# The state-space mixer's scan over 32 blocks: one pass over all 64 groups in place of two passes over 32 groups each

**Profile.** One profiled execution on the slowest core, in us unless ns is written; L12 is line 12 of the kernel. 1 busy time (PEld: TensorE's weight loads), 2 busy tenths in 40 slices (PEclk: granted clock), 3 DMA queues, 4 the chain that ended last, 5 costly groups with the idle time before them and its releaser, 6 DMA issues.

```text
span 3529.4 us, 53002 instructions
## 1 busy us (share of the span) xinstructions
PE 2779.8 (79%) x19100; PEld 1658.6 (47%) x19100; DVE 2221.0 (63%) x5057; ACT 1397.8 (40%) x3589; POOL 873.6 (25%) x780
## 2 busy tenths in 40 slices
PE   4988798778776887786675977777667999999998
PEld 3876344233222433331144822222115889877997
DVE  4855766868777666778735467777775247513276
ACT  1213444434334344443335233344444347423275
POOL 0001433334433343343500033344441000000000
PEclk6989999999998988987677998999868999999999
DMA  8888999999999999999958599999996335333353
GB/s 330 309 312 354 421 420 420 420 420 406 421 420 393 420 407 414 413 415 386 405 231 269 224 419 420 420 414 421 419 415 242 149 109 187 152 116 110 127 190 125
DMA packets 177181, 1152.87 MB, mean 327 GB/s; under 512 B 21892, under 2 KB 30508, under 8 KB 43324
## 3 DMA queue, kind: packets, MB, share of 16 engines
q0 software_dynamic: 111632, 810.60, 55.8%
q1 hardware_dynamic: 59132, 321.70, 24.3%
q10 hardware_dynamic: 6192, 17.67, 1.3%
HBM read 1128.60 MB, written 21.27 MB: 326 GB/s over the span
## 4 chain that ended last, share of the span: by engine, by line
PE 39%; DMA 38%; DVE 10%; issue 6%; ACT 5%; POOL 1%; SPq 1%; ACTq 0%; DVEq 0%; POOLq 0%
DMA AR<-in_peer_uv,AR 34%; PE PS L2933 11%; PE PS L1306 6%; DVE AR L1494 3%; DMA W<-in_ada_w 3%; PE PS L658 3%; PE PS L1264 2%; PE PS L3431 2%; PE PS L388 2%; PE PS L2103 2%; DVE AR L1469 1%; POOL AR L1518 1%; PE PS L2736 1%; PE PS L519 1%; ACT AR L1380 1%
## 5 line engine op out<-in xcount | busy, mean ns | idle before, releaser
L1306 PE MATMUL PS<-AR 64*64 64x512 f32 x6144 | 971.3, 711 | 511.9 <-ACT AR L1380 510.2
L1494 DVE CUSTOM_DVE_ANT_0 AR<-AR,H 128x1024 f32<-128x1024 f32 x768 | 939.0, 1225 | 529.1 <-DMA AR<-in_peer_uv,AR 523.0
L1518 POOL DMA_INDIRECT AR<-in_peer_uv,AR x768 | 869.0, 1132 | 1587.5 <-PE PS L1306 1126.2
L1306 PEld LDWEIGHTS PS<-AR 64*64 64x64 f32 x6144 | 179.3, 147 | 954.0 <-ACT AR L1380 840.5
L1375 ACT ACTIVATE SM<-SM 128x1 f32<-128x1 f32 x768 | 155.4, 202 | 1162.2 <-DVE SM L1494 1161.4
L1264 PE MATMUL PS<-HT,W 128*128 128x256 f32 x1280 | 422.7, 435 | 0.0
L1264 PEld LDWEIGHTS PS<-HT,W 128*128 128x128 f32 x1280 | 214.8, 197 | 418.0 <-issue 406.7
L1380 ACT ACTIVATE AR<-AR,SM 128x64 f32<-128x64 f32 x768 | 267.1, 348 | 25.1
L2933 PE MATMUL PS<-XP,WP 128*128 128x256 f32 x2112 | 258.4, 284 | 6.6 <-ACT AR L3107 3.5
L2933 PEld LDWEIGHTS PS<-XP,WP 128*128 128x128 f32 x2112 | 257.3, 193 | 8.9 <-DVE WP L3130 3.8
L1377 ACT ACTIVATE SM<-SM 128x1 f32<-128x1 f32 x768 | 226.3, 295 | 25.0
(11 more groups left out here) (413 smaller groups left out, 3347.2 us busy)
## 6 DMA issues: line engine op xcount, KB each, us to landing
W<-in_ada_w SPq DMA_DIRECT2D x48, 1024.0 KB, 8.1
W<-in_peer_w_q SPq DMA_DIRECT2D x44, 1024.0 KB, 9.5
W<-in_ffn_out SPq DMA_DIRECT2D x22, 1024.0 KB, 4.8
W<-in_ffn_gate SPq DMA_DIRECT2D x20, 1024.0 KB, 4.8
W<-in_ffn_val SPq DMA_DIRECT2D x20, 1024.0 KB, 4.8
W<-in_cm_w_in SPq DMA_DIRECT2D x16, 1024.0 KB, 8.5
AR<-min_scr SPq DMA_DIRECT2D x16, 1024.0 KB, 8.8
AR<-in_peer_uv,AR POOLq DMA_INDIRECT x768, 15.7
```

The costliest lines, as they stand in the source:

```text
L1306: mm = pe.matmul(PS[c * self.HP:(c + 1) * self.HP, 4 + (u % 2) * 2 + half, :], self.DIAG[rows_, r % 4, :], self.UV[rows_, r % RING, D + c ...
L1494: v.tensor_tensor_reduce(rows_, rows_, H[:, self.tb(u), :], 1.0, 0.0, ALU.mult, ALU.add, self.ACTV[:, u % 2, k:k + 1]).then_inc(u_used.sem, 1)
L1518: g.indirect_dma_start(out=self.UV[:, r % RING, :], out_offset=None, in_=t["peer_uv"], in_offset=bass.IndirectOffsetOnAxis(ap=self.IDS[:, ...
```

**Timings so far.**

| What | Number |
|---|---|
| profiled execution: time / span | 3531.36 us / 3529.4 us |
| busy PE / VectorE / ScalarE | 2779.8 us (79%) / 2221.0 us (63%) / 1397.8 us (40%) |
| chain that ended last | PE 39%, DMA 38%, VectorE 10%, issue 6%, ScalarE 5% |
| VectorE multiply, 128x2048 fp32 (L3130), mean | 2288 ns |
| VectorE multiply of the scan, 128x64 fp32 (L2028), median | 224 ns |
| first scan operation starts (L2024) | 1860.26 us |
| projection starts (L2103) | 1932.86 us |

**Computes.**

```python
def _ssm_direction(u_lat, u_ctx, a_r, a_i, bb_r, bb_i, c_r, c_i, need_ctx_out):
    def inject(u):
        return (jnp.einsum("lgc,gpc->lgp", u, bb_r), jnp.einsum("lgc,gpc->lgp", u, bb_i))
    def readout(h_r, h_i):
        return jnp.einsum("lgp,gcp->lgc", h_r, c_r) - jnp.einsum("lgp,gcp->lgc", h_i, c_i)
    hc_r, hc_i = _diag_scan(a_r, a_i, *inject(u_ctx))
    hx_r, hx_i = _diag_scan(a_r, a_i, *inject(u_lat), h0=(hc_r[-1], hc_i[-1]))
    ...
    return readout(hx_r, hx_i), None
...
    # in _ssm_mixer: forward, and backward over the reversed tokens
    y_lat = yf_x + yb_x[::-1]
...
    y = y.reshape(u.shape).astype(u.dtype) + d_skip * u
    val, gate = jnp.split(jax.nn.gelu(y) @ w_out, 2, axis=-1)
    return val * jax.nn.sigmoid(gate)
```

**Patch.** The two passes become one over both halves: each VectorE operation takes 128 elements per partition in place of 64. All eight chunks are copied before the scan, and the two placing loops of ScalarE become one, with both halves of each quarter of blocks in turn. The first output chunk waits for 14 placing copies of 16 in all, which includes the last quarter of half 0; chunks 4 to 7 wait for 16. The buffer TA moves to a place where it can be larger.

```diff
--- before.py
+++ after.py
@@ -1889,7 +1889,7 @@
         SLO = [view(14464 + i * 2048, 2, CG, P) for i in range(3)]
         DT = [view(20608 + i * 1024, T8, CG, GDIM) for i in range(3)]
         STATES_T = [HT[:, 4 + 2 * i:6 + 2 * i, SEQ:SEQ + COLS] for i in range(2)]
-        TA, TB_ = (view(24704 + i * GROUPS, 2, HALF) for i in range(2))
+        TA, TB_ = view(29440, 2, 2, HALF), view(24704, 2, 2, HALF)
         X_UC = [view(at, T8, P)[0:XB] for at in (24960, 25984)]
         X_UCG = [view(at, CG, P)[0:XB] for at in (27008, 28032)]
         G1X, TMP, SG = view(27392, D), view(28416, 2, COLS), view(28928, 2, COLS)
@@ -2014,28 +2014,25 @@
 
 
 
-            def dve_scan(self, h, between=None):
-                gr = slice(h * HALF, (h + 1) * HALF)
-                if h == 0:
-                    v.wait_ge(step_in.sem, self.si + 16)
-                v.wait_ge(vf_saved.sem, self.states.vf + (h + 1) * NCH // 2)
-                v.wait_ge(vb_saved.sem, self.states.vb + (h + 1) * NCH // 2)
-                at = h * (1 + (XB - 1) * self.STEPS)
-                v.tensor_copy(VX[h][:, 0], C_ST[:, :, gr]).then_inc(scan, 1)
+            def dve_scan(self):
+                both = view(0, 2, XB + 1, 2, HALF)
+                by_half = lambda x: x.rearrange("p r (h g) -> p h r g", h=2)
+                v.wait_ge(step_in.sem, self.si + 16)
+                v.wait_ge(vf_saved.sem, self.states.vf + NCH)
+                v.wait_ge(vb_saved.sem, self.states.vb + NCH)
+                v.tensor_copy(both[:, :, 0], by_half(C_ST)).then_inc(scan, 1)
                 for j in range(1, XB):
-                    n = at + 1 + (j - 1) * self.STEPS
+                    n = 1 + (j - 1) * self.STEPS
                     v.wait_ge(scan, n)
-                    v.tensor_tensor(TA, A8R[:, :, gr], VX[h][:, j - 1], ALU.mult).then_inc(scan, 1)
-                    v.tensor_tensor(TB_[:, ::-1], A8S[:, ::-1, gr], VX[h][:, j - 1], ALU.mult).then_inc(scan, 1)
+                    v.tensor_tensor(TA, by_half(A8R), both[:, :, j - 1], ALU.mult).then_inc(scan, 1)
+                    v.tensor_tensor(TB_[:, :, ::-1], by_half(A8S)[:, :, ::-1], both[:, :, j - 1], ALU.mult).then_inc(scan, 1)
                     v.wait_ge(scan, n + 1)
-                    v.tensor_tensor(VX[h][:, j], VX[h][:, j], TA, ALU.add).then_inc(scan, 1)
+                    v.tensor_tensor(both[:, :, j], both[:, :, j], TA, ALU.add).then_inc(scan, 1)
                     v.wait_ge(scan, n + 3)
-                    v.tensor_tensor(VX[h][:, j], VX[h][:, j], TB_, ALU.add).then_inc(scan, 1)
-                    if between:
-                        between(j)
+                    v.tensor_tensor(both[:, :, j], both[:, :, j], TB_, ALU.add).then_inc(scan, 1)
 
             def act_place(self, h, q):
-                a.wait_ge(scan, h * (1 + (XB - 1) * self.STEPS) + 1 + (8 * q + 7) * self.STEPS)
+                a.wait_ge(scan, 1 + (8 * q + 7) * self.STEPS)
                 src = VX[h][:, 8 * q:8 * q + 8].rearrange("p k r g -> p r g k")
                 a.copy(HST[h][0:64, :, :, 8 * q:8 * q + 8], src[0:64]).then_inc(placed, 1)
                 a.copy(HST[h][64:P, :, :, XB - 8 - 8 * q:XB - 8 * q], src[64:P][:, :, :, ::-1]).then_inc(placed, 1)
@@ -2044,7 +2041,7 @@
 
             def pe_out(self, c):
                 h = c // (NCH // 2)
-                pe.wait_ge(placed, 8 * (h + 1))
+                pe.wait_ge(placed, 14 + 2 * h)
                 pe.wait_ge(slo_in[c % 3], (c // 3 + 1) * 16)
                 pe.wait_ge(dt_in[c % 3], (c // 3 + 1) * self.N_D)
                 if c >= 2:
@@ -2509,15 +2506,11 @@
                     statex.act_keep(c)
                 if c:
                     statex.act_forward(c - 1)
-                if c > NCH // 2:
-                    outs.act_place(0, c - NCH // 2 - 1)
+            for q in range(4):
+                for h in range(2):
+                    outs.act_place(h, q)
             outs.act_save(0)
             for c in range(1, NCH):
-                if c == 2:
-                    outs.act_place(1, 0)
-                if c == 3:
-                    for q in range(1, 4):
-                        outs.act_place(1, q)
                 outs.act_save(c)
                 outs.act_gelu(c - 1)
             outs.act_gelu(NCH - 1)
@@ -2584,15 +2577,9 @@
 
             drain(normd.variances((1,)))
             drain(normd.apply((1,)))
-            for c in range(NCH // 2):
+            for c in range(NCH):
                 statex.dve_backward(c)
-
-            def backward_of(j):
-                if j % 7 == 0:
-                    statex.dve_backward(NCH // 2 + j // 7 - 1)
-
-            outs.dve_scan(0, backward_of)
-            outs.dve_scan(1)
+            outs.dve_scan()
             outs.dve_project()
             norm2d.scales()
             for tb in range(2):
```

**Effect.** Slower: a run takes 0.59% more time than it did.

The changed kernel takes 3551.96 us (median of five runs, 3550.13 to 3560.26) against 3532.39 us for the kernel before, measured beside it (five runs). The ratio is 1.0059, with a 95% interval of 1.0046 to 1.0072, formed from all runs (the two medians alone give 1.0055): slower, by about 20 us. The profiled execution took 3551.96 us, span 3550.1 us.

The account below looks back on a forecast made before the run. The prediction took the chain from state sums through scan, output chunks and refills to the projection as the bound: scan end about 5 us earlier, but five refills behind it make the projection 15 us later; 3549 us, range 3543 to 3555.

Parts of the forecast that it names:

- five refills: Output chunks' matrix and lag loads: all five now stand behind the scan; before, four were hidden under half 1's scan.
- a wide step would cost 1.06 us against 0.79: VectorE scan: 64 more elements add about 0.067 us per operation, 0.27 us over a step's four; 33 us for the scan.
- the scan would run from about 1877 to 1910 us: Scan: waits for the last chunk's matrices at 1872.75, then some 4 us of sum, turn and copies; ends about 5 us earlier.
- the first output chunk would be done near 1915 us: Behind the scan: first output chunk starts after the last placing copies, 2.2 us behind the scan, near 1912; done near 1915.
- four refill pitches of 4.9 us and 8.7 us for the last one: SP queue behind the scan: from 1915, four pitches of about 4.9 us and 8.7 us put the last output chunk at 1943.
- projection and all behind it would shift by the same 15 us: After the output chunks: the last refill is ready 15 us later, and projection and all that follows shift with it.
- one way to end not slower: Matrices several microseconds before 1872.75, wide operations hardly dearer, refills 3.8 us each: last output chunk near 1926, time 3533 us.

**Why the prediction was right in its direction and its cause, with two terms too small.**

The forecast was 3549 us (3543 to 3555), slower with a chance of 0.85, from five refills (loads of matrices and lags into the output chunks' buffers) that move behind the scan. The kernel took 3551.96 us against 3532.39 us, ratio 1.0059 (1.0046 to 1.0072). The main cause is that move. Three buffers hold the matrices and lags of three output chunks; the other five sets can only be loaded as output chunks finish. Two passes let the first four chunks finish, and four refills start, under the second pass; one pass puts all of it behind the scan. With the five refills left out, the changed kernel took 3537.36 us (1.0012), and with six buffers, so that three of the refills are issued at the scan's start or under it, 3535.56 us (1.0012). With the two narrow passes kept and only the outputs held back until both were placed, the kernel took 3559.71 us (1.0071): that part of the change alone makes the loss.

The account at the projection's start, in the traces: it comes 21.27 us later. The scan and its placing copies let the first of the output chunks that stand behind it start 2.46 us earlier (1914.36 in place of 1916.82 us). The stretch behind grew from 16.04 us for four chunks to 39.77 us for eight. Of these 23.73 us, 18.86 are refills (39.77 less the 20.91 us of the kernel with its refills left out), and 4.87 are the output work of four more chunks, some 6.9 us, less the 2.00 us that the last output chunk of the kernel before waited for its refill. TensorE's timeline of the kernel before has that wait, and the start of the fifth output chunk at 1916.82 us:

```profile
1916.82 0.65 PE L2058 MATMUL PS<-AR 128*32 128x128 f32 x8 [9.43 <-ACT AR L2041]
...
1928.35 0.43 PE L2058 MATMUL PS<-AR 128*32 128x128 f32 x8 [2.00 <-DMA AR<-lag_scr]
```

The steps of the forecast, one by one:

- That a wide step would cost 1.06 us against 0.79: it did, and the scan took some 33 us as forecast. VectorE's chain of dependent steps shrank from 62 x 0.79 = 49 us to 31 x 1.06 = 33 us, but the scan's end came only 2.5 us earlier. The first pass had run while TensorE and the loads finished chunks 4 to 7, and the single pass must wait for all of them: from its first step to its end the scan shrank by 21.5 us (54.16 to 32.68, as four copies and a short wait had stood between the steps), but it began 18.98 us later.
- That the scan would run from about 1877 to 1910 us: it ran from 1879.21 to 1912.15, some 2.2 us late. The matrices of the last chunk took 9.95 us to land, not 8.66, and sum, turn and copies 5.08 us (1874.13 to 1879.21), not some 4.
- That the first output chunk would be done near 1915 us and free the first buffer: 1917.2 us, late by as much as the scan.
- That four refill pitches of 4.9 us and 8.7 us for the last one would follow. This is the term that was mis-sized most. The queue issued a refill every 4.61 us, faster than the DMA engines moved it: the output chunks came 5.70 us apart, the backlog grew, and where the first refill was in use 8.3 us after its issue began (1917.21 to 1925.55), the last was after 12.7 us (1935.65 to 1948.35), not 8.7. The 8.7 us had been read from a refill that found the queue idle for 5.5 us. The 4.9 us, a pitch of issues, were a little too long: the four took 18.4 us in place of 19.6, which hid part of the miss. So the last output chunk started at 1948.35 us in place of 1943.3: 2.2 us of that came with the late scan, and 2.8 us are the refills (31.1 us from the first issue to the last output chunk, in place of 28.3).
- That projection and all behind it would shift by the same 15 us: the last output chunk shifted by 20.00 us and the projection by 21.27, since from that chunk's start to the projection took 5.78 us, at a granted TensorE clock of 0.72, in place of 4.51 us at 1.00, which is 2.4 GHz (TensorE busy for 4.29 and 2.81 us of it). The projection took 57.21 us in place of 55.52. Neither slowdown of TensorE was forecast. Of the 22.96 us at the projection's end, 20.7 were left at the end of the profiled executions (3550.1 against 3529.4 us), and 19.6 us between the medians; where the stages behind took 2.3 us less was not followed, so luck made up part of what the terms lacked. As a difference the forecast was some 14 us (3549 less 3535.09) against the 19.6 measured; the time itself came within 3 us also because the kernel before measured 2.7 us lower beside the changed one.

The forecast named one way to end not slower: earlier matrices, wide steps hardly dearer than narrow ones, and refills of 3.8 us. None of the three came.

The Trainium skill, page "DMA: Bandwidth & Descriptors", section "Rules for kernel authors", says to issue a DMA early and to wait late for its semaphore. The runs agree: three of the five refills issued at the scan's start or under it, rather than behind it, are worth the difference of 1.0059 and 1.0012. The same section advises against many small transfers and says that under 64 KB one pays mostly overhead. Here each chunk's lags are eight transfers of 64 KB, just at that size. With the matrices' refills left out, so that only the lags were refilled, the chunks came 4.26 us apart, as long as eight issues took (4.28 us), at a DMA share of 0.43 in a stretch of 5 us; that they would be faster as one transfer wasn't tried.

**What to carry to other kernels.**

Before two passes are merged into one, ask what ran under the second: here not so much the work that overlapped it (some 6.9 us for four output chunks) as the buffer refills which that work released (18.86 us). When refills move behind a long step, count how many there are beyond the buffers, and take their time from a run of them that keeps the DMA engines full, not from the issues or from a lone transfer (here 12.7 us for the last one, against 8.7 us for one alone). If the merged pass is wanted, the buffers have to hold more sets ahead of it: with six in place of three nearly the whole loss was gone, and still nothing was won (1.0012): the merged pass has to wait for the last input and so ended only 2.5 us earlier in the changed kernel, while eight output chunks in place of four stood behind it (21.67 us in place of 16.04).

**What was not expected of the hardware.**

- Refills of one 1 MB transfer to 128 partitions and eight of 64 KB, each to 16 partitions, filled the DMA engines at 261 to 284 GB/s (share 1.04 to 1.06). In the kernel before, a stretch of weight and matrix loads, 1 MB each, filled them at 422 GB/s (window of the same form, with the busy time of PE, PEld, DVE, ACT and POOL ahead of clock, share and GB/s). Whether the small transfers or the mix lower the rate, no run here shows.

```profile
1880.00:1892.00 12.00, 0.90 (x5) 0.50 (x3) 11.04 (x55) 6.07 (x8) 0.00 (x0) 0.50 1.02 422
```

- The projection began at a lower granted clock in every kernel but the one before, also where the output chunks waited for no transfer: a mean of 0.50 to 0.64 over its first four microseconds, 0.57 in the kernel with two passes and its outputs held back. So it does not go with the single pass. What these five share is that TensorE idled 35.9 to 36.4 us ahead of the first output chunk and then did all eight; in the kernel before it idled 11.39 and 9.43 us, each time ahead of four. Windows of TensorE (stretch, length, busy, granted clock, DMA share, GB/s), first the kernel before, then the one without refills; in each, the four microseconds ahead of the projection and its first four:

```profile
1928.90:1932.90 4.00, 2.29 (x53) 1.00 0.51 170
1932.90:1936.90 4.00, 4.00 (x19) 1.00 0.99 306
```

```profile
1929.90:1933.90 4.00, 2.20 (x52) 0.97 0.51 162
1933.90:1937.90 4.00, 3.96 (x11) 0.60 0.96 350
```

Ahead of it TensorE was busy about alike (2.29 and 2.20 us), at 2.4 GHz nearly throughout; then it fell to a mean of 0.60, between the levels of 1.2 and 2.4 GHz, in the one and not in the other. It cost 1.6 us (57.07 against 55.52 us for the projection). Why it fell there stays open; the idle time alone does not say it, as in between the kernel without refills had 1.00 (1917 to 1929.9 us).
